# Where the last attention unit's turn, the states' transposes and the first two tiles' attention rows stand in a hybrid attention and RG-LRU layer

### Which function is being tuned?

```
z = x @ w_in + b_in        # split into q, k, v, gate of attention, LRU input, gate of LRU
A = windowed grouped-query attention (16 heads, 4 KV heads of 64), ALiBi, sinks,
    chunks of 64 frames, keys of the chunk and of the two before it
B = causal depthwise conv (width 4) -> RG-LRU (block-diagonal gates, scan)
u = concat(A * silu(gate_a), B * silu(gate_l))          # 1024 + 1024 columns
y = LayerNorm(2**0.25 * x + u @ w_out)                  # w_out is 2048 x 2048
```

### Which lines change?

In each pass the last unit's `o_turn` is taken out of the walk over the list and put behind the LRU rows of tile 0, and in pass 1 `states` goes with it. The attention rows of tiles 0 and 1 go in the order `FIRST_TILES` instead of by column groups, and the plan's count of finished groups (`ym`), by which DVE waits, follows. The diff:

```
+FIRST_TILES = [(0, 0), (0, 1), (1, 0), (0, 2), (1, 1), (0, 3), (1, 2), (1, 3)]
...
         for p in range(2):
-            for cg in range(4):
-                for t in range(2):
-                    n += 1
-                    self.ym[(p, t, cg)] = n
+            for t, cg in FIRST_TILES:
+                n += 1
+                self.ym[(p, t, cg)] = n
...
-            for st in STEPS[p]:
+            assert STEPS[p][-1] == ("O", nun - 1)
+            for st in STEPS[p][:-1]:
...
             e.wait_ge(lr_d.sem, NLD * 8 * (p + 1))
-            if p == 1:
-                states()
             e.wait_ge(woB_in.sem, 16 * 4)
             for t in range(2):
                 for cg in range(4):
                     bank_wait(4 * t + cg)
                     y_part(p, t, cg, list(range(8, 16)))
+                if t == 0:
+                    o_turn(p, nun - 1)
+                    if p == 1:
+                        states()
...
-            for cg in range(4):
+            for t, cg in FIRST_TILES:
                 e.wait_ge(woA_in[cg].sem, 16 * (p + 1))
-                for t in range(2):
-                    y_part(p, t, cg, list(range(8)))
+                y_part(p, t, cg, list(range(8)))
```

### What did one profiled run look like?

The page is one execution under the profiler, slowest core; times in us unless marked ns, Lnnn a source line. Parts: engine busy times, 40 slices in busy tenths (PEclk is TensorE's granted clock), DMA queues, the critical chain, the costliest instruction groups (busy, mean ns, idle before and its releaser), DMA issues.

```text
span 947.4 us, 17336 instructions; the slowest of 8 cores (940.5 to 947.4 us)
## 1 busy us (share of the span) xinstructions
PE 888.9 (94%) x5928; PEld 480.6 (51%) x5928; DVE 574.0 (61%) x1082; ACT 522.9 (55%) x886; POOL 71.4 (8%) x137
## 2 busy tenths in 40 slices
PE   4789999999999989999989999999999997999993
PEld 1235655444554534444556866666666655444441
DVE  1025578777788722746715486777879786055655
ACT  0055579987978902212273479698897986031221
POOL 9000010000000040000020000000000000000000
PEclk9999999999999989999999999999999999999997
DMA  9998066634344299996596224232223223964423
GB/s 123 162 185 146 11 102 99 103 45 74 62 57 61 39 178 238 231 227 177 184 160 98 42 35 74 46 68 46 48 44 68 46 45 68 200 238 164 162 84 111
DMA packets 27069, 103.06 MB, mean 109 GB/s; under 512 B 4188, under 2 KB 7388, under 8 KB 20648
## 3 DMA queue, kind: packets, MB, share of 16 engines
q0 software_dynamic: 19920, 60.33, 41.6%
q1 hardware_dynamic: 7064, 41.62, 12.6%
HBM read 144.53 MB, written 18.14 MB: 172 GB/s over the span
## 4 chain that ended last, share of the span: by engine, by line
PE 76%; DVE 7%; DMA 6%; issue 5%; ACT 4%; POOL 2%; DVEq 0%; ACTq 0%; POOLq 0%; SPq 0%
PE p_PS L523 38%; PE p_PS L689 25%; DMA s_wb<-win 5%; PE p_PS L642 3%; PE p_PS L536 3%; PE p_PS L668 2%; PE p_PS L617 2%; PE p_PS L580 1%; ACT s_P L857 1%; DMA yp<-s_yy 1%; DVE s_yy L1156 1%; PE p_PS L681 1%; POOL s_w L1203 1%; POOL s_xT L1200 1%; DVE s_gA L921 1%
## 5 line engine op out<-in xcount | busy, mean ns | idle before, releaser
L523 PE MATMUL p_PS<-s_xT,s_wb 128*128 128x512 bf16 (+2 forms) x2528 | 465.5, 340 | 7.2 <-DMA s_wb<-win 3.4
L523 PEld LDWEIGHTS p_PS<-s_xT,s_wb 128*128 128x128 bf16 x2528 | 239.7, 98 | 198.0 <-issue 13.4
L899 ACT ACTIVATE p_PS<-s_yy,s_lnst 128x2048 f32<-128x2048 f32 (+1 forms) x17 | 33.5, 1972 | 216.0 <-DVE s_lnst L1181 216.0
L689 PE MATMUL p_PS<-s_woB,s_uT 128*128 128x512 bf16 (+1 forms) x544 | 130.4, 388 | 4.3 <-ACT p_PS L899 4.3
L689 PE MATMUL p_PS<-s_woA,s_uT 128*128 128x512 bf16 (+1 forms) x544 | 126.2, 379 | 0.0
L1173 DVE SCALAR_TENSOR_TENSOR s_yy<-s_yy,p_PS 128x512 f32<-128x512 f32 (+1 forms) x68 | 44.9, 683 | 115.2 <-PE p_PS L689 100.2
L857 ACT ACTIVATE s_P<-s_ssc,s_negm 128x193 bf16<-128x193 f32 (+3 forms) x272 | 100.3, 449 | 9.2 <-DVE s_osb L1056 8.8
L689 PEld LDWEIGHTS p_PS<-s_woB,s_uT 128*128 128x128 bf16 (+1 forms) x544 | 54.4, 100 | 71.8 <-issue 11.3
L689 PEld LDWEIGHTS p_PS<-s_woA,s_uT 128*128 128x128 bf16 (+1 forms) x544 | 53.6, 99 | 63.8
L1196 POOL DMA_DIRECT2D s_wb<-win x62 | 33.0, 542 | 654.7 <-PE p_PS L523 643.3
L913 DVE SCALAR_TENSOR_TENSOR s_gbuf<-s_tA,s_gbuf 128x512 f32<-128x512 f32 (+2 forms) x40 | 23.8, 598 | 91.7 <-ACT s_gbuf L800 91.3
(11 more groups left out here) (133 smaller groups left out, 861.1 us busy)
## 6 DMA issues: line engine op xcount, KB each, us to landing
s_wb<-win POOLq DMA_DIRECT2D x62, 512.0 KB, 6.3
s_yy<-xp SPq DMA_DIRECT2D x16, 1024.0 KB, 11.2
yp<-s_yy SPq DMA_DIRECT2D x15, 1024.0 KB, 4.8
s_woA<-wouta POOLq DMA_DIRECT2D x8, 1024.0 KB, 16.0
s_xT<-xt POOLq DMA_DIRECT2D x16, 272.0 KB, 69.5
s_xT<-xt POOLq DMA_DIRECT2D x16, 256.0 KB, 18.7
s_woB<-woutb POOLq DMA_DIRECT2D x4, 1024.0 KB, 14.2
s_w<-w POOLq DMA_DIRECT2D x16, 128.0 KB, 16.7
```

What stands on the lines that cost most here:

```text
L523: ins = e.matmul(PS[:, b, 0:hi - lo], lhsT=wpart(p, i, k), rhs=xT[:, k, lo:hi], start=(k == 0), stop=(k == 15))
L689: ins = e.matmul(PS[0:nr, b, :], lhsT=uT[:, k, t * 128:t * 128 + nr], rhs=rhs, start=(k == 8), stop=(k == 7))
```

### How long did it take before?

| | us |
|---|---|
| median of 3 runs (946.94 to 947.53) | 947.53 |
| the profiled execution | 948.46 |
| its span, core 7, the slowest | 947.4 |
| PE busy | 888.9 (94%) |
| DVE busy | 574.0 (61%) |
| ACT busy | 522.9 (55%) |

### What did the forecast say?

PE is dense, so only its waits or matmuls at the lower clock can be won back. Pass 0 gives 1.6 and pass 1 4.1, together 5.7 us: from 947.53 to 941.8, range 939.3 to 945.1.

### Did it help?

Faster: a run takes 0.66% less time than it did.

The changed kernel takes 940.53 us (median of 6 executions, 940.09 to 944.62) against 947.53 before: a ratio of 0.9934, 95% interval 0.9915 to 0.9953. Timed again it took 942.61 against 947.14 (ratio 0.9951, 0.9938 to 0.9964). The forecast was 941.8, a ratio of 0.9940, inside both intervals. The profiled execution took 940.43.

A forecast was written before the change was run, and what follows sets the result against it.

The forecast's parts named there:

- The waits for the turn: Seam before the output projection: LRU matmuls ahead of the last turn cover PE's waits, gaining 2.04 (pass 0) and 1.63 (pass 1).
- The clock: LRU rows: low clock costs 2.5 and 1.6 us; 0.8 taken as gain in pass 1, none counted in pass 0.
- The states' transposes: Pass 1, behind the turn: left at 1.66 us at the lower clock, with the 0.69 wait ahead of them remaining.
- The order: Attention rows: tile 0's fourth group sixth instead of seventh; square waits shrink to 0.4 and 0.75, gaining 1.73 per pass.
- The weights in pass 0: woA3 wanted at 361.2, lands at 361.7 and sets tile 0's end; PE gains 3.3 us at the third tile.
- The weights in pass 1: woA3 wanted at 826.0, landed at 827.74 before; taken as just in time because the residual's load is issued 5.5 later.
- the rival of the weights binding in both passes: woA3 lands no earlier in pass 1, whose gain is then 2.4: 943.5 us; chance 0.18.
- What pass 0 keeps: DVE bound by tile 7's reload, so 1.6 of 3.3 us stays; K-copy wait grows from 1.54 to about 3.2.
- The rival on the reload chain: Tile 7's reload on core 7 takes 7.0 us instead of 9.5, pass 0 keeps 3.3: 940.1 us; chance 0.24.
- The residual's first load: Pass 1: issued at 810.1, 5.5 later, landing at 826.3 after 16.2 us; costs 0.3 at most.
- The slow rival: Residual's first load of pass 1 lands too late, third tile at 843.0, 6.9 late: 952.8 us; chance 0.04.
- Core 7: Slowest core, core 6 1.0 us behind; the forecast was worked out on it and expected it to stay slowest.

The follow-up runs named there:

- order_only: Changed kernel with turn and states' transposes put back ahead of the LRU rows, only the attention rows' order changed: 942.9 us, ratio 0.9955 to the kernel before.
- residuals_behind_woA2: Changed kernel, but in both passes tile 0's residual load waits for woA2 and tile 1's for woA3: 941.8 us, ratio 0.9943 to the kernel before.
- residual_behind_woA1: Changed kernel, but SP holds tile 0's residual load back until woA1 has landed: 942.6 us, ratio 0.9957 to the kernel before.
- residual_late_pass_1: Changed kernel, but in pass 1 tile 0's residual load waits for woA2, tile 1's issued right behind it: 941.8 us, ratio 0.9947 to the kernel before.
- turn_only: Changed kernel with the old order of the attention rows, only turn and states' transposes moved: 943.4 us, ratio 0.9958 to the kernel before.
- woA3_asked_later: Changed kernel, but tile 1's third group goes ahead of tile 0's fourth, so woA3 is needed after six groups: 943.3 us, ratio 0.9958 to the kernel before.

### Why was the prediction right, and where it wasn't?

- **The waits for the turn (2.04 and 1.63).** Gone, as said; the turn itself waits for nothing.
- **The clock.** I took 0.8 us in pass 1 and left it out in pass 0. On core 7 the 64 LRU matmuls took 15.3 us from start to start in pass 0 (16.31 before) and 15.5 in pass 1, turn and transposes left out (15.44 before): gains of 1.0 and nothing. As a mean of the cores the attention rows start 3.1 to 3.5 us earlier in pass 0 and 2.9 to 3.4 in pass 1; less the waits and the transposes that is 1.0 to 1.5 and 0.5 to 0.9. The term's size in pass 1 was right for the mean, not for the core that I took it on.
- **The states' transposes.** Left at 1.66, they took 0.87 (802.15 to 803.02), since the clock was up there: a gain of 0.8 that I didn't count. The wait ahead of them stayed, 0.65 as against 0.69.
- **The order (1.73 each).** Right by itself, as order_only shows. The waits for the square shrank to 0.20 and 0.61; I had 0.4 and 0.75. Missed: the clock's fall behind that wait, 1.7 us on two cores of before's profile and on none after.
- **The weights in pass 0.** woA3 was to be wanted at 361.2 and to land at 361.7, a wait of 0.5; core 7 waited 0.90, five cores waited.
- **The weights in pass 1.** This step failed: I took woA3 as just in time, since the residual's load moves back by 5.5 us. Core 7 waited 0.68, cores 3 and 0 as well, and the slowest core 2.34; in the second profile five cores waited, up to 3.63. The mean landing came 1.1 and 0.4 us earlier, not 1.7 or more, and core 7's, on which I had worked it out, 0.7. That was the rival of the weights binding in both passes, whose mechanism holds on the slowest cores, though not its 943.5. The Trainium skill (DMA: Bandwidth & Descriptors, "Queues, rings and completion order", on arbitration) has each DMA engine take turns between queues by packets; by my estimate from it 2.7 us would have come back to the weights. The two means lie below that. The 3.3 us of residuals_behind_woA2 in pass 0 are in line with it, the nothing of residual_behind_woA1 only if all that counts is what has landed ahead of woA3; tile 1's load in pass 0, worth 0.6 at most, speaks against that. What sets a single landing stays open.
- **What pass 0 keeps (1.6).** This step failed too. Tile 7's reload on core 7, issued 104.1 us behind the value matmuls (104.8 before), was used 6.6 us after its issue instead of 9.5. So DVE waited 1.20 for PE at the last eviction, not for the reload, and the K copy's wait is 1.41, not 3.2. Pass 0 kept all: the middle is 0.2 to 0.4 us shorter as a mean, not 1.7 longer. The rival on the reload chain, to which I gave 0.24, is what happened.
- **The residual's first load.** Issued 10.6 us behind the value matmuls (forecast 10.1), landed in 14.7 (16.2); DVE's first eviction began at 818.20 and the last waited for PE. The slow rival's price was seen in residual_late_pass_1: landing 26.8 us behind the value matmuls, 3.00 us of wait and 1.6 of low clock (core 0).
- **Core 7.** It was slowest before partly because its value matmuls of pass 0 ended at 335.96, and after at 333.07; other cores moved the other way, and the means of the eight (334.4, then 333.4 and 334.4) show that the change did not do this. I read one core's lateness as the kernel's. From the value matmuls of pass 0 to its end core 7 gained 7.9 us (611.4 to 603.5), not 5.7, and 2.9 more by coming earlier; the time is now set by cores on which woA3 binds.

The sum, 5.7 us, lies between the two measured gains, 7.0 and 4.5. That is partly luck, as errors cancel: too little in pass 0 (1.6 for 3.5 to 3.9), somewhat too much for the slowest core in pass 1.

### What carries over to other kernels?

Price a wait of TensorE with what may follow it: here waits of 2 to 4 us were followed, in half of the cases or more, by matmuls at half clock that mostly cost another 1.7 us, so moving a wait is no gain, and shrinking it from 2.3 to 0.6 gives more than 1.7. Before filling idle time ahead of a load's first use, take the load away once: its run bounds what its landing costs. Filling can't bring the work behind the load forward past that landing: here it gave nothing, with the residual's loads where they were (944.5) and with them behind the weights (941.6 instead of 938.7). Cut every core's timeline at the same points and compare means; the slowest core of one profile is a draw.

### What did the runs show of the hardware?

- **Cores drift apart in pairs.** In the profile after, the end of the value matmuls in pass 1 was 795.4 and 791.7 on cores 0 and 1, 790.8 and 793.8 on cores 2 and 3, 793.3 and 789.5 on 4 and 5, 789.8 and 792.7 on 6 and 7, and in each pair the later core's woA3 also landed later behind it: 27.1 and 23.6, 24.6 and 27.1, 25.8 and 24.3, 24.3 and 27.1. The second profile shows the same in all four pairs (27.9 and 23.9, 24.9 and 27.1, 28.3 and 25.9, 27.7 and 24.2). The Trainium skill (HBM Reference, Specifications (TRN2)) says that the two cores of a memory domain share its bandwidth; that fits, and no run here had one core of a pair idle to show it.
- **The clock's fall behind a wait is not a matter of its length alone.** For the square, 2.34 us was followed by the low clock on 2 of 8 cores before, 4 of 8 in turn_only and 6 of 8 in woA3_asked_later; 1.93 in pass 0 on none of 24. For woA3, 3.23, 3.35 and 3.67 were not, 2.03 and 2.22 were. What else decides it stays open.
